# Four tiles of a decoder trunk handed from the mixer to the MLP without passing through memory

### What is the reference?

```python
for l in range(DEPTH):
    h = rms_norm(x, attn_norm[l])
    mix, nk, nv, ns = mixer(h, k_bufs[l], v_bufs[l], states[l], pos0, n_prefix_valid, ...)
    x = x + jnp.einsum('ble,ed->bld', mix, w_o[l])          # residual that the MLP adds to
    h = rms_norm(x, mlp_norm[l])                            # the MLP's input
    u = jnp.square(jax.nn.relu(jnp.einsum('bld,df->blf', h, w_up[l])))
    x = x + jnp.einsum('blf,fd->bld', u, w_down[l])
```

### What does the change do?

The three tiles of the first group, and the fourth of the second (slot 3, which the first group doesn't use), get a `direct` slot. For these four, H2T writes into the slot of `hTm` itself, and H2 and PLH are left out. XST writes the residual from its tile X into the slot of `xacc` in place of `xp`, and PLD is left out. UP then waits for the two VectorE writes of each such tile, DN for the XST. The lag of direct tiles has a constant of its own, `LAG_D`, with the same value as `LAG`, 9. All other tiles go on as before.

```diff
+LAG_D = 9
...
+    for gi, grp in enumerate(groups):
+        for slot, t in enumerate(grp):
+            t['direct'] = slot if gi == 0 or gi == 1 and slot >= len(groups[0]) else None
...
-        add('H2', t)
-        h2_last[0] = t['k']
-        later_ready.append([LAG, t['g']])
+        if t['direct'] is None:
+            add('H2', t)
+            h2_last[0] = t['k']
+        later_ready.append([LAG if t['direct'] is None else LAG_D, t['g']])
...
-        add('PLH', groups[gi][slot], gi=gi, slot=slot, u=up_end[slot])
+        if groups[gi][slot]['direct'] is None:
+            add('PLH', groups[gi][slot], gi=gi, slot=slot, u=up_end[slot])
...
-        add('PLD', groups[gi][slot], gi=gi, slot=slot, prior=slot_prev[slot])
+        if groups[gi][slot]['direct'] is None:
+            add('PLD', groups[gi][slot], gi=gi, slot=slot, prior=slot_prev[slot])
...
# UP
-                    for slot in s['ch']:
-                        en.wait_ge(hm_ld[slot], s['gi'])
+                    for slot, t_ in zip(s['ch'], s['on']):
+                        if t_['direct'] is None:
+                            en.wait_ge(hm_ld[slot], s['gi'])
+                        else:
+                            for n in t_['hm']:
+                                en.wait_ge(mb_done[n % 3], n)
...
# H2T
-                    en.wait_ge(hp_st, s['prior'])
                     en.wait_ge(mb_full, m)
-                    ins = e.tensor_tensor(out=hst[:, half * 4:half * 4 + 4, :], in0=MB[m % 3][:].rearrange("p (k t) -> p k t", k=4),
+                    if t['direct'] is None:
+                        en.wait_ge(hp_st, s['prior'])
+                        dst = hst[:, half * 4:half * 4 + 4, :]
+                    else:
+                        dst = hTm[:, half * 4:half * 4 + 4, t['direct'] * 128:t['direct'] * 128 + 128]
+                    ins = e.tensor_tensor(out=dst, in0=MB[m % 3][:].rearrange("p (k t) -> p k t", k=4),
...
# DN
-                    en.wait_ge(xa_ld[slot], s['gi'])
+                    if t['direct'] is None:
+                        en.wait_ge(xa_ld[slot], s['gi'])
+                    else:
+                        en.wait_ge(xp_st[t['xs']], t['k'])
...
# XST
-                    e.dma_start(out=xp[t['g'] * 128:(t['g'] + 1) * 128, :], in_=xtile(t)[:]).then_inc(xp_st[t['xs']].h, xp_st[t['xs']].up(t['k'], 16))
+                    dst = xp[t['g'] * 128:(t['g'] + 1) * 128, :] if t['direct'] is None else xacc[:, t['direct'], :]
+                    e.dma_start(out=dst, in_=xtile(t)[:]).then_inc(xp_st[t['xs']].h, xp_st[t['xs']].up(t['k'], 16))
```

More of the change, by code:

```diff
@@ L633, in mlp @@
                         for fc in range(4):
-                            ups.append(dict(q=q, gi=gi, ui=ui, fc=fc, ch=ch, c0=ch[0] * 128, ntok=ntok, ut_free=ut_dn[ui]))
+                            ups.append(dict(q=q, gi=gi, ui=ui, fc=fc, ch=ch, on=[grp[s_] for s_ in ch], c0=ch[0] * 128, ntok=ntok, ut_free=ut_dn[ui]))
                     if prev is not None:
```

### Where does the old version spend its time?

One profiled execution on the slowest core, in us unless ns is written; L12 is line 12 of the kernel. 1 busy time (PEld: TensorE's weight loads), 2 busy tenths in 40 slices (PEclk: granted clock), 3 DMA queues, 4 the chain that ended last, 5 costly groups with the idle time before them and its releaser, 6 DMA issues.

```text
span 2758.5 us, 53590 instructions; the slowest of 8 cores (2716.7 to 2758.5 us)
## 1 busy us (share of the span) xinstructions
PE 2486.1 (90%) x16249; PEld 1440.3 (52%) x16249; DVE 1527.8 (55%) x3176; ACT 1331.8 (48%) x3322; POOL 816.3 (30%) x1284
## 2 busy tenths in 40 slices
PE   3758999999699989989999999989899888999898
PEld 1335556666466555545555555545455445555454
DVE  0424555665366567646566555555456545567556
ACT  2545455565355533445555534454455655543312
POOL 2423223332233310233443312223344453320000
PEclk7889999999899999999999999999999999999999
DMA  9967546446777988796664973253233522245622
GB/s 171 140 94 178 169 144 175 131 134 158 170 144 157 197 218 263 177 210 157 155 160 130 230 229 108 93 174 141 81 104 114 195 85 85 60 121 165 201 95 96
DMA packets 202291, 414.14 MB, mean 150 GB/s; under 512 B 73136, under 2 KB 109152, under 8 KB 200544
## 3 DMA queue, kind: packets, MB, share of 16 engines
q1 hardware_dynamic: 170416, 334.44, 38.4%
q0 software_dynamic: 31600, 76.29, 18.9%
HBM read 405.04 MB, written 143.65 MB: 199 GB/s over the span
## 4 chain that ended last, share of the span: by engine, by line
PE 66%; DMA 10%; ACT 8%; issue 6%; DVE 5%; POOL 3%; SPq 1%; ACTq 0%; DVEq 0%; POOLq 0%
PE MB L1211 17%; PE MB L1219 17%; PE FB L991 14%; PE BB L1124 5%; DMA hTm<-hp 2%; PE FB L1012 1%; DMA wu<-w_ub 1%; DMA w_in_sb<-w_in 1%; PE MB L1021 1%; DMA x<-xacc 1%; PE BB L996 1%; PE FB L1036 1%; ACT uT L1464 1%; PE BB L1091 1%; POOL ft L1848 1%
## 5 line engine op out<-in xcount | busy, mean ns | idle before, releaser
L1211 PE MATMUL MB<-hTm,wu 128*128 128x384 bf16 (+3 forms) x4608 | 714.1, 300 | 69.6 <-DMA hTm<-hp 40.2
L1219 PE MATMUL MB<-wd,uT 128*128 128x512 bf16 x2880 | 731.6, 384 | 13.8 <-DVE xacc L1703 10.0
L1696 DVE TENSOR_TENSOR uT<-uT 128x384 bf16<-128x384 bf16 (+3 forms) x576 | 271.0, 471 | 621.1 <-ACT uT L1464 618.0
L1703 DVE SCALAR_TENSOR_TENSOR xacc<-MB,r2t,xacc 128x512 f32<-128x512 f32 x720 | 532.9, 746 | 144.7 <-PE MB L1219 133.9
L991 PE MATMUL FB<-w_in_sb,hT 128*128 128x512 bf16 (+1 forms) x2504 | 568.3, 372 | 38.7 <-DMA w_in_sb<-w_in 29.9
L1211 PEld LDWEIGHTS MB<-hTm,wu 128*128 128x128 bf16 x4608 | 436.0, 99 | 285.7 <-issue 91.2
L1464 ACT ACTIVATE uT<-MB 128x384 bf16<-128x384 f32 (+3 forms) x576 | 245.1, 427 | 534.2 <-PE MB L1211 531.6
L1219 PEld LDWEIGHTS MB<-wd,uT 128*128 128x128 bf16 x2880 | 270.5, 100 | 283.5 <-issue 41.5
L991 PEld LDWEIGHTS FB<-w_in_sb,hT 128*128 128x128 bf16 x2504 | 244.0, 99 | 286.8 <-issue 63.3
L1244 ACT ACTIVATE ft<-FB,sstat 128x512 f32<-128x512 f32 x135 | 92.7, 687 | 207.4 <-PE FB L991 202.9
L1124 PE MATMUL BB<-w_o_sb,tq 128*128 128x512 bf16 x720 | 173.2, 384 | 4.6 <-ACT tq L1389 4.3
(11 more groups left out here) (210 smaller groups left out, 3448.4 us busy)
## 6 DMA issues: line engine op xcount, KB each, us to landing
wu<-w_ub SPq DMA_DIRECT2D x136, 512.0 KB, 5.2
wd<-w_db SPq DMA_DIRECT2D x68, 1024.0 KB, 6.1
X<-x SPq DMA_DIRECT2D x53, 512.0 KB, 5.1
xp<-X SPq DMA_DIRECT2D x45, 512.0 KB, 4.5
xacc<-xp SPq DMA_DIRECT2D x43, 512.0 KB, 8.2
w_ub<-w_up POOLq DMA_DIRECT2D x40, 512.0 KB, 9.8
w_db<-w_dn POOLq DMA_DIRECT2D x20, 1024.0 KB, 18.2
x<-xacc SPq DMA_DIRECT2D x32, 512.0 KB, 5.9
```

The costliest lines, as they stand in the source:

```text
L1211: ins = e.matmul(MB[m % 3][:, 0:ntok], lhsT=wu[:, kc, f0:f0 + 128], rhs=hTm[:, kc, s['c0']:s['c0'] + ntok], start=(kc == 0), stop=(kc == 7))
L1219: ins = e.matmul(MB[m % 3][0:np_, :], lhsT=uT[s['ui']][:, fc, s['off']:s['off'] + np_], rhs=wd[:, fc, half * 512:(half + 1) * 512], start= ...
L1696: e.tensor_tensor(out=u_, in0=u_, in1=u_, op=ALU.mult).then_inc(usq_done.h, usq_done.up(un))
L1703: e.scalar_tensor_tensor(out=xh, in0=MB[m % 3][0:np_, :], scalar=r2t[0:np_, t['g']:t['g'] + 1], in1=xh, op0=ALU.mult, op1=ALU.add).then_in ...
```

### How fast was the old version?

| what | value |
|---|---|
| time, median of 3 | 2751.71 us (lowest 2746.46, highest 2878.84) |
| profiled execution | 2759.53 us, span 2758.5 us on core 6 |
| spans of the 8 cores | 2716.7 to 2758.5 us |
| TensorE matmul busy | 2486.1 us, 90% |
| VectorE / ScalarE / GpSimd busy | 55% / 48% / 30% |
| `hp<-hst`, 45 transfers of 256 KB | median 5.1 us from issue to landing |
| `xp<-X`, 45 of 512 KB | median 4.5 us |
| `xacc<-xp`, 43 of 512 KB | median 8.2 us |
| `hTm<-hp`, 43 of 256 KB | median 5.1 us |

### What was expected?

TensorE bounds most of the span, busy 90%, but not around the change; about 23 us of waits removed, perhaps 3 us gained from the clock, some 3 us given back to weights: 2729 us, range 2712 to 2746 us.

### Did it help?

Change in run time: -0.8%.

Three runs of the changed kernel took 2726.90, 2731.83 and 2733.23 us, against 2746.46 to 2754.90 us before: a ratio of 0.992 (95% interval 0.9894 to 0.9946), some 22 us. The profiled execution took 2731.83 us, with core 3 the slowest at 2730.8 us. The rows ahead of the prediction are of core 6, and so are those of after: 2758.5 us became 2720.6 us there. That is one core in one execution each; the mean of the eight cores fell by 19.3 us between these two executions.

The account below looks back on a forecast made before the run.

Parts of the forecast that it names:

- The wait is the sum, not the round trip: Ahead of the first up matmuls: TensorE's two input waits go, minus 19.5 to 28.4 us together by core.
- The waits vanish rather than shrink: First up matmuls: VectorE's write ends at about 146 us, before TensorE runs out of other work, so both waits vanish.
- The residual isn't waited for: The residual's one transfer is needed only at the down products, much later; no size given.
- The clock, a term of 3 us: Stretch of the second wait: the clock, 0.74 there, recovers earlier, worth perhaps 3 us on 13.61 us of matmuls.
- Some 3 us given back to weights: Weights cast in flight are wanted sooner from a queue no emptier, costing some 3 us of the gain.
- The strongest way to the other side: Up matmuls next wait for weights, returning the whole gain: 2752 us or somewhat above; no separate chance given.

### Why was the prediction right, and where its terms were off?

The main cause: TensorE waited 23.3 us per core (mean of eight, 19.5 to 28.4) for the first MLP tiles' input, which had gone to memory and was on its way back, and it held the mixer's matmuls behind it in its program order. The change takes that wait to zero on every core; what TensorE waits for the input of later groups stays as it was (8.6 us per core before, 8.9 after). With the input alone written straight into the MLP's buffer, and the residual still through memory, the kernel took 2735.84 us, 0.9933 of the time before (0.991 to 0.9956); with the residual alone moved directly, 2750.88 us, 0.9996 (0.9979 to 1.0012); with the whole change and transfers of the old size put back, for which no up matmul waits, 0.9931 (0.9904 to 0.9959). The change itself is at 0.992 (0.9894 to 0.9946), 2726.90 to 2733.23 us; the forecast was 2729 us, 0.8% less.

- **The wait is the sum, not the round trip.** The prediction took minus 19.5 to 28.4 us from TensorE's idle time and not the 30.07 us of the two transfers (14.79 and 15.28 us). That held: the mean of the cores' spans over all runs counted fell by 22.1 us, from 2738.7 to 2716.6 us. The 23 us of the sum are the mean of the cores; core 6, the last in the profiled execution, had 28.4, but the last core is another one from run to run. On core 6 the first wait was 21.02 of those 30.07 us; the other 9 had passed before the up matmul's turn.
- **The waits vanish rather than shrink.** They did. On core 6 VectorE's write is done at 147.8 us, the up matmul that needs it has its turn at 157.0 us, and from 150.06 us until then TensorE is at the mixer's matmuls. Nothing else was in the way: in the stalled stretch, 160 to 176 us, it now does 14.31 us of matmuls.
- **The residual isn't waited for.** Moved directly by itself, it doesn't shift the slowest core's time, as forecast (needed only at the down products). What the prediction left out is its side effect: with one transfer of 512 KB less per tile, and none of it through memory, the input's round trip was shorter, 24.1 us for 28.0 in the mean of the cores, and the waits 18.1 us for 23.3. This can't be added to the gain, since the whole change removes that round trip.
- **The clock, a term of 3 us.** It was put at the second wait, 210 to 230 us, where the granted clock did go from 0.74 to 1.00 on core 6. The matmuls right behind the first wait ran slowly too: eight up matmuls took 1.86 us at 176.2 us, eight take 0.87 us at 157.2 us after. Core 6 from 176 to 220 us, before and after (length, busy us of each engine, clock, DMA share, GB/s):

```profile
176.00:220.00 44.00, 33.60 (x226) 20.28 (x227) 13.73 (x36) 24.87 (x60) 12.66 (x24) 0.85 0.45 98
...
176.00:220.00 44.00, 40.16 (x302) 24.46 (x301) 24.54 (x54) 25.44 (x67) 16.56 (x29) 0.96 0.61 147
```

By these an estimate is 33.60 x 0.15 = 5.0 us lost to the clock before and 40.16 x 0.04 = 1.6 us after, 3.4 us less (rough, as a window's clock is a mean that counts idle time too). The lead grows from 24.1 us at the first addition into the residual to 26.1 at the 101st, 2.8 us more than the 23.3 us of waits. Both fit the term, but no run isolates it.

- **Some 3 us given back to weights: about the size, another place.** The prediction set these against weights wanted sooner from a queue no emptier. Its rows don't show that weights fill the queues, but the trace does: from 140 to 180 us on core 6 GpSimd's queue, which loads the up weights, took 65.7% of the DMA engines' time. In the first 500 us TensorE's waits for the up weights were at most 3.2 us on any core (before: 3.3). They rose later: over the whole span, its waits for the transfers that bring up weights from `w_ub` went from 17.1 to 21.3 us per core (mean of eight). On core 0 one of 16.14 us stands at 689 us, where that core's longest before was 5.4 us; core 6 had one of 15.57 us before and has 12.02 now. With the input's half alone the mean was 19.1 us. It differs between cores and executions as much as between kernels, so that the change causes it isn't shown.
- **The strongest way to the other side did not come.** That was a stall that hid the weights' transfers, so that the gain would return as waits for weights. It hid little: even with the old traffic put back, the waits for up weights in the first 500 us were 4.1 us per core, 2.2 us more than before.

Most of the 14.79 us that a transfer of 256 KB took on core 6 before looks like waiting among other transfers, though no run isolates that. Of the five such stores that the core issued in the first 300 us the quickest landed in 2.3 us, the median in 7.8 us, and the DMA engines were 97% busy during the longest. By the Trainium skill, "DMA: Bandwidth & Descriptors", section "Anatomy of one DMA — SWDGE (gpsimd) path", a transfer (its fit is for GpSimd's path) costs about 2.0 us plus its bytes over 436 GB/s; an estimate from that page is 2.0 + 0.6 = 2.6 us for 256 KB. The trace agrees with it at the quickest, 2.3 us; the median of 7.8 us and the longest of 14.8 us are far above it, and the measurement decides.

Giving the round trip more time didn't do what removing it did. With the first three tiles handed to the MLP 24 steps of the mixer after their projection rather than 9, the wait was still 7.3 to 11.7 us, the first up matmul on core 6 started at 175.86 us (176.20 before), and the whole took 1.0152 of the time before (1.0099 to 1.0205). That longer lag also reorders everything behind it, so the loss isn't the price of the wait alone; the direct write leaves the order as it was.

### What carries over to other kernels?

Price a removed round trip by the idle time that the consumer's engine, which runs in program order, shows in front of it, not by the length of the transfers, and ask what the same engine would wait for next. Where a buffer's slot has no earlier owner, as at the start of a staged pipeline, the producer can write into it directly. Here the waits that this removed stood where the DMA engines were 95% busy; a stage with idle ones wasn't tried. Lowering the traffic beside a transfer that is waited for can't be counted on top once that wait is gone.

### What was not expected of the hardware?

Leaving out the store and the load also freed SyncE's queue. Before, it issued the load of `hp` at 121.10 us, when the store had landed, and the next tile's load right after; core 6, SyncE's timeline:

```profile
108.19 0.32 SPq L2109 DMA_DIRECT2D hp<-hst  x1
121.10 0.61 SPq L2114 DMA_DIRECT2D hTm<-hp  x1
121.81 0.80 SPq L2121 DMA_DIRECT2D xacc<-xp  x1
122.70 3.72 SPq L1991 DMA_DIRECT2D X<-x_a  x1
```

After:

```profile
110.39 0.33 SPq L2009 DMA_DIRECT2D X<-x_a  x1
```

The load of the tile's `X` went out 12.3 us earlier. By the Trainium skill, "DMA: Bandwidth & Descriptors", section "Anatomy of one DMA — SWDGE (gpsimd) path", DMA engines don't wait on semaphores: the issuing engine's sequencer does, before it dispatches. The rows agree, in that 12.91 us passed between store and load with nothing else issued (121.10 less 108.19). It didn't carry the gain: with the old transfers and their waits put back into SyncE's program, that load went out at 123.80 us again on core 6, and the kernel still took 0.9931 of the time before.
